# A decoder layer on eight cores: the memory tokens loaded chunk by chunk from GpSimd's queue into half the buffer, and a new order of all work

### Which function is being tuned?

```python
hn = rms_norm(h, attn_norm_g)
q_a, k_a, v_a, c_q, c_kv, k_r, q_m = split(hn @ w_in)
y_a = swa_sink_attention(q_a, k_a, v_a, positions, swa_sinks)   # window 128, 16 heads of 64
q_b, kv_b = rms_norm(c_q) @ w_uq, rms_norm(c_kv) @ w_ukv        # 4 heads, rope part of 64
y_b = mla_causal_attention(q_nope, q_rope, k_nope, k_rope, v_b)
kv_m = rms_norm(mem, mem_norm_g) @ w_mem_kv                     # mem is 256 x 2048
y_m = memory_cross_attention(q_m, k_m, v_m)                     # 4 heads of 128
h = h + concatenate([y_a, y_b, y_m]) @ w_out
fn = rms_norm(h, ffn_norm_g)
out = h + (silu(fn @ w_gate) * (fn @ w_up)) @ w_down            # inner width 5632
```

### Which lines change?

The memory tokens are loaded by GpSimd's queue, one chunk of 128 KB at a time, once the lent place of the high parts is done, and from the fifth chunk on when TensorE is done with the chunk that lay there. Their buffer has two pairs of chunks in place of four and lies wholly in the room of `x_own`. The room after the x buffers is a place for weights from the last `xs` slot on. The two chunks of the first x pair are split, squared and copied apart from each other. The orders of all engines and of the loads are rewritten.

```diff
-XN, MN = 3, 4
+XN, MN = 3, 2
...
-    slot.xs.0 slot.xs.1 slot.xs.2 slot.xs.3 slot.qa.0 slot.xs.4 slot.xs.5 slot.qa.1 slot.qa.2 slot.qa.3
-    slot.qa.4 slot.xs.6 slot.qa.5 slot.qa.6 slot.qa.7 sum.x.0 slot.xs.7 fold.kr slot.cm.0 fold.qa slot.cm.1
...
+    slot.xs.0 slot.xs.1 slot.xs.2 slot.xs.3 slot.xs.4 slot.qa.0 slot.qa.1 slot.qa.2 slot.qa.3 slot.xs.5
+    slot.xs.6 slot.qa.4 slot.qa.5 sum.x.0 slot.qa.6 slot.qa.7 slot.xs.7 slot.cm.0 slot.cm.1 fold.kr turn_v.0
...
+    first_sq.0 first_hi.0 hi.xs.0.0 hi.xs.0.1 first_hi.1 hi.xs.0.3 first_sq.1 hi.xs.0.2 hi.xs.1.0 x_sq.1 x_hi.1
+    hi.xs.1.1 hi.xs.2.0 x_sq.2 x_hi.2 hi.xs.2.1 x_hi.3 x_sq.3 x_hi.4 hi.xs.3.0 hi.xs.3.1 x_sq.4 hi.xs.4.0
...
+    lo.xs.0.0 lo.xs.0.1 first_lo.0 lo.xs.0.2 first_lo.1 lo.xs.0.3 lo.xs.1.0 own.0 x_lo.1 lo.xs.1.1 lo.xs.2.0
...
-    gains first.0 piece.0 piece.1 first.1 piece.2 piece.3 xs.1 x.1 x.2 qa.0 xs.2 x.3 xs.6 xs.3 qa.2 x.4 xs.5
-    xs.4 qa.1 x.5 smalls qa.7 x.6 cm.1 qa.3 cm.6 qa.4 x.7 xs.7 cm.3 qa.6 qa.5 uk.0 cm.2 o1.0 cm.0 uq.1 cm.4
-    gu0.0 o1.2 cm.5 o0.7 cm.7 mem.0 uq.0 o0.6 o1.7 o0.5 o0.3 o1.3 o0.0 uv.0 o1.4 gu0.1 o1.1 causal mem.1 m.6
-    o0.2 o0.1 mem.2 gu0.2 m.1 mem.3 m.0 gu0.3 m.3 m.2 m.5 m.7 gu0.4 o0.4 gu0.5 gu0.6 mem.4 m.4 mem.5 gu0.7 gu1.0
-    gu1.1 mem.6 mem.7 o1.6 o1.5
+    gains first.0 piece.0 piece.1 first.1 piece.2 piece.3 xs.1 x.1 x.2 qa.0 xs.2 xs.3 x.3 xs.6 x.4 cm.3 qa.1
+    xs.4 x.5 xs.5 qa.2 x.6 qa.3 smalls cm.1 x.7 xs.7 o1.0 qa.5 qa.4 cm.6 qa.6 qa.7 uk.0 cm.0 cm.5 cm.2 cm.4 o0.4
+    gu0.0 cm.7 o1.4 o1.2 o1.3 o0.2 uq.0 uq.1 o0.1 gu0.1 o0.6 o0.5 o1.1 o0.7 o0.0 m.1 gu0.2 causal o0.3 gu0.3
+    uv.0 gu0.4 m.0 gu0.5 gu0.6 gu0.7 m.2 o1.7 gu1.0 m.3 m.4 m.7 o1.6 m.5 gu1.1 m.6 o1.5
-                       OWN_PLACE: after_stage("values.5"), X_PLACE: after_stage("values.5"),
+                       OWN_PLACE: after_stage("values.5"), X_PLACE: LAST_X,
...
-        mem_raw, mem_lo = at("mem_raw", [P, 2 * MN, MEM], R2 + 16 * KB), at("mem_lo", [P, 2 * MN, MEM], R2 + 16 * KB, F32R)
...
-        x_own, mem_hi = at("x_own", [P, KC, T], OWN_AT), at("mem_hi", [P, 2 * MN, MEM], OWN_AT, F32R)
-        k_m, v_m = at("k_m", [P, HM, MEM], OWN_AT), at("v_m", [P, MEM // P, HM * P], R2 + 16 * KB)
+        x_own = at("x_own", [P, KC, T], OWN_AT)
+        mem_raw = [at(f"mem_raw{j}", [P, 2, MEM], OWN_AT + (4 * j + 2) * KB) for j in range(MN)]
+        mem_lo = [at(f"mem_lo{j}", [P, 2, MEM], OWN_AT + (4 * j + 2) * KB, F32R) for j in range(MN)]
+        mem_hi = [at(f"mem_hi{j}", [P, 2, MEM], OWN_AT + 4 * j * KB, F32R) for j in range(MN)]
+        k_m, v_m = at("k_m", [P, HM, MEM], OWN_AT), at("v_m", [P, MEM // P, HM * P], OWN_AT + 4 * KB)
...
-        def mem_at(c):
-
-            return c % (2 * MN)
+        def mem_at(tiles, c):
+
+            return tiles[c // 2 % MN][:, c % 2]
...
-                elif r in (OWN_PLACE, X_PLACE):
+                elif r == X_PLACE:
+                    sp.wait_ge(slot_done, LAST_X + 1)
+                elif r == OWN_PLACE:
                     sp.wait_ge(values_done, 4)
...
-                elif kind == "mem":
-                    sp.wait_ge(slot_done, (LAST_X if i < MN else AT["m", i - MN]) + 1)
-                    sp.dma_start(mem_raw[:, mem_at(2 * i):mem_at(2 * i) + 2], dram["memT"][i]).then_inc(mem_in[i], 16)
...
-                    if i == 0:
-                        act.wait_ge(slot_done, max(LAST_OWN, LENT_LAST["mem_hi"]) + 1)
-                        act.wait_ge(sum_done, SUM_END["ckv"])
-                    act.wait_ge(mem_in[i // 2], 16)
-                    A.activation(mem_hi[:, mem_at(i)], mem_raw[:, mem_at(i)], ACT.Copy,
+                    act.wait_ge(mem_in[i], 16)
+                    A.activation(mem_at(mem_hi, i), mem_at(mem_raw, i), ACT.Copy,
                                  scale=gain[:, G_MEM + i:G_MEM + i + 1]).then_inc(mem_hi_done, 1)
                 elif stage == "m_sq":
                     act.wait_ge(mem_in[i], 16)
                     if i == 0:
                         act.wait_ge(values_done, 2)
-                    elif i >= 2:
-                        act.wait_ge(mem_summed, i - 1)
-                    src = mem_raw[:, mem_at(2 * i):mem_at(2 * i) + 2].rearrange("p c q -> p (c q)")
-                    A.activation((msq if i else msum)[:], src, ACT.Square).then_inc(mem_squared, 1)
+                    elif i >= 4:
+                        act.wait_ge(mem_summed, i // 2 - 1)
+                    dst = (msq if i > 1 else msum)[:, i % 2 * MEM:(i % 2 + 1) * MEM]
+                    A.activation(dst, mem_at(mem_raw, i), ACT.Square).then_inc(mem_squared, 1)
+                elif stage == "first_hi":
+                    act.wait_ge(gain_in, 16)
+                    act.wait_ge(x_first[i], 16)
+                    A.activation(xg_hi[:, i], x_sb[:, i], ACT.Copy,
+                                 scale=gain[:, G_ATT + i:G_ATT + i + 1]).then_inc(xg_hi_done, 1)
+                elif stage == "first_sq":
+                    act.wait_ge(x_first[i], 16)
+                    A.activation(xsum[:, i * S:(i + 1) * S], x_sb[:, i], ACT.Square).then_inc(x_squared if i else first_squared, 1)
                 elif stage == "x_hi":
-                    if i == 0:
-                        act.wait_ge(gain_in, 16)
-                    else:
-                        act.wait_ge(x_in[i], 16)
+                    act.wait_ge(x_in[i], 16)
                     for c in (2 * i, 2 * i + 1):
-                        if i == 0:
-                            act.wait_ge(x_first[c], 16)
                         A.activation(xg_hi[:, x_at(c)], x_sb[:, x_at(c)], ACT.Copy,
                                      scale=gain[:, G_ATT + c:G_ATT + c + 1]).then_inc(xg_hi_done, 1)
                 elif stage == "x_sq":
-                    if i:
-                        act.wait_ge(x_in[i], 16)
-                    else:
-                        act.wait_ge(x_first[0], 16)
-                        act.wait_ge(x_first[1], 16)
+                    act.wait_ge(x_in[i], 16)
                     if i >= 3:
                         act.wait_ge(x_summed, i - 2)
-                    dst = xsq[:, i % 2] if i else xsum[:]
                     src = x_sb[:, x_at(2 * i):x_at(2 * i) + 2].rearrange("p c q -> p (c q)")
-                    A.activation(dst, src, ACT.Square).then_inc(x_squared, 1)
+                    A.activation(xsq[:, i % 2], src, ACT.Square).then_inc(x_squared, 1)
...
-                    if name == "mv1":
+                    if name[:2] == "mv":
                         dve.wait_ge(slot_done, LAST_MEM + 1)
                     else:
                         dve.wait_ge(mem_out, MEM_OUT[{"mk0": "mk1", "mk2": "mk3"}.get(name, name)])
-                    dve.wait_ge(slot_done, AT["m", 5] + 1)
+                        dve.wait_ge(slot_done, AT["m", 6] + 1)
...
                 elif stage == "mem_lo":
                     dve.wait_ge(mem_hi_done, i + 1)
-                    dve.wait_ge(mem_squared, i // 2 + 1)
-                    V.scalar_tensor_tensor(mem_lo[:, mem_at(i)], mem_raw[:, mem_at(i)], gain[:, G_MEM + i:G_MEM + i + 1],
-                                           mem_hi[:, mem_at(i)].bitcast(F32), ALU.mult, ALU.subtract).then_inc(mem_split, 1)
+                    dve.wait_ge(mem_squared, i + 1)
+                    V.scalar_tensor_tensor(mem_at(mem_lo, i), mem_at(mem_raw, i), gain[:, G_MEM + i:G_MEM + i + 1],
+                                           mem_at(mem_hi, i).bitcast(F32), ALU.mult, ALU.subtract).then_inc(mem_split, 1)
                 elif stage == "m_add":
                     if i > 1:
                         dve.wait_ge(mem_summed, i - 1)
                     if i < KC // 2:
-                        dve.wait_ge(mem_squared, i + 1)
+                        dve.wait_ge(mem_squared, 2 * i + 2)
                         V.tensor_tensor(msum[:], msum[:], msq[:], ALU.add).then_inc(mem_summed, 1)
...
+                elif stage == "first_lo":
+                    dve.wait_ge(x_squared if i else first_squared, 1)
+                    dve.wait_ge(kept if i else first_kept, 1)
+                    dve.wait_ge(xg_hi_done, i + 1)
+                    V.scalar_tensor_tensor(xg_lo[:, i], x_sb[:, i], gain[:, G_ATT + i:G_ATT + i + 1],
+                                           xg_hi[:, i].bitcast(F32), ALU.mult, ALU.subtract).then_inc(xg_done, 1)
...
-            for j in range(KC // 2):
-                if j:
-                    pool.wait_ge(x_in[j], 16)
-                else:
-                    pool.wait_ge(x_first[0], 16)
-                    pool.wait_ge(x_first[1], 16)
+            for c, done in enumerate((first_kept, kept)):
+                pool.wait_ge(x_first[c], 16)
+                G.tensor_copy(hT[:, c], x_sb[:, c, OWN]).then_inc(done, 1)
+            for j in range(1, KC // 2):
+                pool.wait_ge(x_in[j], 16)
                 G.tensor_copy(hT[:, 2 * j:2 * j + 2], x_sb[:, x_at(2 * j):x_at(2 * j) + 2, OWN]).then_inc(kept, 1)
+
```

(57 more changed lines are left out.)

### Where does the old version spend its time?

The page is one execution under the profiler, slowest core; times in us unless marked ns, Lnnn a source line. Parts: engine busy times, 40 slices in busy tenths (PEclk is TensorE's granted clock), DMA queues, the critical chain, the costliest instruction groups (busy, mean ns, idle before and its releaser), DMA issues.

```text
span 627.6 us, 7189 instructions; the slowest of 8 cores (621.4 to 627.6 us)
## 1 busy us (share of the span) xinstructions
PE 500.8 (80%) x2480; PEld 255.8 (41%) x2480; DVE 142.4 (23%) x269; ACT 124.0 (20%) x214; POOL 7.8 (1%) x28
## 2 busy tenths in 40 slices
PE   1989979997899999799999866666665765667667
PEld 1877545374338788433333211221121211134444
DVE  2554354576153565330000000000000000000000
ACT  3443313654333453220000000000000000000000
POOL 2100000000000000000000000000000000000000
PEclk9999979999799999899999999999999999989989
DMA  7699999998799895899999999999999999999997
GB/s 213 204 303 309 339 336 333 339 333 269 267 326 311 298 308 201 281 323 344 341 343 345 334 324 344 336 348 344 328 340 339 348 340 341 328 335 344 327 354 250
DMA packets 32577, 198.81 MB, mean 317 GB/s; under 512 B 4256, under 2 KB 5408, under 8 KB 10656
## 3 DMA queue, kind: packets, MB, share of 16 engines
q1 hardware_dynamic: 32400, 198.24, 93.9%
q10 hardware_dynamic: 144, 0.13, 0.1%
HBM read 197.83 MB, written 0.52 MB: 316 GB/s over the span
## 4 chain that ended last, share of the span: by engine, by line
PE 42%; SPq 33%; DMA 20%; issue 2%; ACT 2%; DVE 1%; ACTq 0%; DVEq 0%
SPq L578 32%; PE bank L781 19%; DMA raw<-w_down 11%; PE bank L653 4%; DMA raw<-w_own 4%; PE bank L655 4%; PE bank L654 4%; DMA raw<-w_out 2%; DMA x_sb<-xT 2%; PE bank L805 1%; PE bank L692 1%; PE bank L693 1%; PE bank L694 1%; PE bank L891 1%; DMA raw<-w_x 1%
## 5 line engine op out<-in xcount | busy, mean ns | idle before, releaser
L781 PE MATMUL bank<-raw,hg 128*64 128x512 f32 x704 | 162.1, 598 | 48.0 <-DMA raw<-w_gate_up 46.5
L781 PEld LDWEIGHTS bank<-raw,hg 128*64 128x64 f32 x704 | 50.1, 136 | 151.8 <-issue 151.7
L781 PE MATMUL bank<-raw,hid 128*64 128x512 f32 x176 | 42.8, 601 | 24.0 <-DMA raw<-w_down 23.1
L805 PE MATMUL bank<-raw,hid 128*64 128x256 f32 x352 | 45.7, 401 | 19.4 <-DMA raw<-w_down 19.4
L1363 DVE TENSOR_TENSOR w_lo<-raw,w_hi 128x1024 fp32r<-128x1024 f32 (+3 forms) x36 | 37.5, 1045 | 54.0 <-ACT w_hi L1049 54.0
L653 PE MATMUL bank<-xg_hi,w_hi 128*128 128x512 f32 (+1 forms) x96 | 36.3, 378 | 15.3 <-DVE xg_lo L1396 12.7
L1160 ACT ACTIVATE lifted<-bank 128x512 f32<-128x512 f32 (+1 forms) x17 | 10.0, 589 | 185.0 <-PE bank L781 183.5
L1049 ACT ACTIVATE w_hi<-raw 128x1024 fp32r<-128x1024 f32 (+3 forms) x36 | 33.4, 936 | 57.8 <-PE bank L721 26.5
L805 PEld LDWEIGHTS bank<-raw,hid 128*64 128x64 f32 x352 | 30.3, 143 | 35.0 <-issue 28.3
L655 PE MATMUL bank<-xg_hi,w_lo 128*128 128x512 f32 (+1 forms) x96 | 35.6, 371 | 0.0
L654 PE MATMUL bank<-xg_lo,w_hi 128*128 128x512 f32 (+1 forms) x96 | 35.4, 369 | 0.0
(11 more groups left out here) (223 smaller groups left out, 498.3 us busy)
## 6 DMA issues: line engine op xcount, KB each, us to landing
raw<-w_gate_up SPq DMA_DIRECT2D x88, 1024.0 KB, 32.7
raw<-w_down SPq DMA_DIRECT2D x41, 1024.0 KB, 33.6
raw<-w_own SPq DMA_DIRECT2D x16, 1024.0 KB, 19.9
raw<-w_out SPq DMA_DIRECT2D x16, 1024.0 KB, 19.4
raw<-w_mem SPq DMA_DIRECT2D x8, 1024.0 KB, 9.9
raw<-w_x SPq DMA_DIRECT2D x7, 832.0 KB, 11.9
x_sb<-xT SPq DMA_DIRECT2D x7, 512.0 KB, 10.7
raw<-w_down SPq DMA_DIRECT2D x10, 256.0 KB, 19.3
```

The lines of the kernel that those rows point to most:

```text
L781: last = mm(bank[BANK[name]][half * T:(half + 1) * T, 0:width], x[:, c], w[:, o:o + width], start=c == 2 * parts[0], stop=c == 2 * parts[- ...
L805: last = mm(bank[b][half * T:(half + 1) * T, LEFT], hid[:, c], w[:, o:o + BLK // 2], start=c == 0, stop=c == FB * BC - 1)
```

### How fast was the old version?

| | |
|---|---|
| measured time, median of 2 runs | 642.18 us (627.63 to 656.72) |
| time of the profiled execution | 629.29 us |
| its span, slowest core | 627.6 us (cores 621.4 to 627.6) |
| TensorE busy | 500.8 us, 80% |
| VectorE, ScalarE, GpSimd busy | 142.4, 124.0, 7.8 us |
| moved by DMA | 198.81 MB, mean 317 GB/s |

### What was expected?

The weight stream at 335 GB/s was taken to set the end, so only bytes landed before about 267 us count. From 628 us, minus 3 (lent megabyte), minus 2.5 (sync queue), plus 2 (stalls) gave about 624 us, range 612 to 641.

### Faster or slower?

The kernel now needs 0.6% more time.

The changed kernel took 634.84 us in the median of 42 runs, the kernel before 630.74 us in 41 runs beside it. The ratio is 1.006 with a 95% interval of 1.0044 to 1.0076: some 3.8 us slower. Some executions of both kernels take 2 to 4% longer with a lower clock on part of the chip; they are counted in these two medians (and in the 642.18 us of the table before), but not in the ratios, the intervals and the times of the experiments. The profiled execution took 631.05 us, with a span of 629.2 us on its slowest core.

A forecast was written before the change was run, and what follows sets the result against it.

The forecast's parts named there:

- 2 us of stalls: Memory slots, 200 to 250 us: half-deep buffer costs 2 us, since smaller loads on another queue should land sooner.
- strongest way to a slower kernel: Memory slots: half-deep buffer starves TensorE 2 to 3 us at each of six refills; time ends at 640 us.
- The lent megabyte: End of the x buffers: one more megabyte of weights can wait there after the x slots, gaining 3.1 us of stream.
- The sync queue, freed of the memory tokens: Sync queue no longer waits for memory tokens, so brings output weights in time; TensorE waited 154.4 to 168.4 us; gains 2 to 3 us.
- the first chunk's own split: Start of kernel: early split saves about 1 us of TensorE's start, but TensorE soon waits for loads; counted as nothing.
- The bound: From 300 us to the end: weight stream sets the time, DMA engines 98% busy at 335 GB/s, TensorE has slack.
- its border: About 267 us, when buffers stop being full: the change gains or loses only in bytes landed before then.

The follow-up runs named there:

- two experiments: Against the changed kernel: four-pair memory buffer, room after x buffers lent only after memory values, 640.07 us; half-deep buffer with that room equally late, 645.28 us.

### Why was the prediction wrong?

It forecast 624 us, slightly faster than before (it started from 628 us); the changed kernel took 634.84 us against 630.74 us, 0.6% slower (ratio 1.006, 1.0044 to 1.0076). The direction came out wrong because one cost was put at a quarter of its size and two gains were counted that the runs do not show.

**The main cause: the half-deep memory buffer starves TensorE. The forecast's cost for it was mis-sized.** The forecast charged 2 us of stalls, on the ground that smaller loads on another queue would land sooner. They landed after 6.9 us in the median, where the pairs had taken 7.6 us, and with two pairs in place of four a refill had to land, be split by ScalarE and VectorE, and be ready within little more than one slot of 5 to 6 us. TensorE's stretch of memory slots grew from 53.0 to 66.2 us on the slowest core, 8.3 us idle and 4.9 us at a lower granted clock, and from 53.0 to 63.4 us in the median of the cores. With the buffer four pairs deep again, the orders and queues as changed and the tokens loaded as early, the stretch took 53.7 us and the kernel 627.46 us; the same kernel with two pairs took 62.8 us for the stretch and 635.65 us in all. Depth costs 8.2 us, four times the 2 us charged. The forecast had named this as the strongest way to a slower kernel, 2 to 3 us at each of six refills and 640 us in the end. The waits came at three places, of 2.3, 3.9 and 2.2 us, and the time rose less because a lead stood against them.

**The queue for the refills is not the reason.** With the refills on ScalarE's queue the time was the same (ratio 1.0062, 1.0025 to 1.0099). In the changed kernel a refill landed after 7.0 us in the median while the weight stream ran at 326 GB/s, and two landed after 3.6 us in the median when it ran at 100 GB/s.

**The lent megabyte: this step failed.** The forecast put it at 3.1 us, a megabyte of stream at 335 GB/s. Without the early place the half-deep kernel has a ratio to before of 1.006 (1.0035 to 1.0084), with it 1.006 (1.0044 to 1.0076): nothing measurable, where 3.1 us would be 0.005. Whether the place would be worth something beside a four-pair buffer was not tried. The reading that fits the traces, argued and not shown apart, is that the stream stands still with full places until TensorE moves on, so that what counts is how far TensorE is when the stream fills up for good; by then, after the memory values, the kernel before had that place as well. The loss of stream time only moved, from before 200 us to the stretch from 220 to 267 us, where it went from 10.0 to 20.0 us.

**The sync queue, freed of the memory tokens: this step failed too.** The forecast counted 2 to 3 us for it, because TensorE was thought to wait 14 us for an output weight and the queue would bring it in time. The row "13.81 DMA raw<-w_out" was misread: it is the time of a transfer on the chain, most of it while TensorE worked (9.3 of the 13.8 us); TensorE's own waits for that weight came to 1.2 us. Nor was the queue freed: it had waited 17.3 us for memory slots ahead of the tokens and 26.3 us for their places, and now waited 57.3 us for their places.

**The rewritten orders were counted at nothing, and a lead went with them.** TensorE reached the memory slots at 186.2 instead of 199.7 us on the slowest core, 13.5 us earlier, and 7.7 us earlier in the median of the cores (185.0 against 192.6 us). On the slowest core the stream ran at 328 to 339 GB/s from 120 to 200 us, where it had 290 to 321. That this lead is worth something is shown by the four-pair kernel with the changed orders and queues, 0.9922 of the kernel before (0.9893 to 0.9951), some 4.9 us faster. How it divides among the orders, the queue and the first chunk's own split was not tried.

**A small cost that was not seen.** The memory values now lie where the last memory tokens were, so their copies wait for the last memory slot, and the new order of VectorE has them ahead of one pair of keys that the scores need. TensorE waited 2.1 us for the squares of those keys. With that one copy put first the wait was gone and the ratio was 1.0032 (1.0007 to 1.0058) instead of 1.006, about 1.8 us; the intervals overlap, so a gain in time is likely but not shown.

**The bound held, its border did not.** From 300 us on the stream runs at 335 GB/s in both kernels, as forecast. But the forecast let everything be decided by the bytes that land before 267 us, and on the slowest core the changed kernel had moved no fewer by then (294 against 292 GB/s); it fell behind from 267 to 300 us, at 301 instead of 334 GB/s, while TensorE was 3.3 us later at the feed-forward part. The four-pair kernel begins that part 8.6 us earlier than the changed one in the median of the cores, and its ratio is lower by 0.0138, some 8.7 us.

The balance in the median of the cores is then: TensorE comes 7.7 us earlier to the memory slots, the half-deep buffer takes 10.4 us, the copy order some 2 us more, and the lent place that the shallow buffer made room for gives nothing. TensorE reaches the feed-forward part 3.3 us later, and the kernel is 3.8 us slower.

### What carries over to other kernels?

A prefetch buffer's depth is judged by what one refill costs from issue to the finished split, against the compute time of what is left in the buffer, with the landing read from the loaded stream and not from the size of the transfer. Here that was 7 us beside the full stream, and a landing seen while the stream stood still (2.7 us at the least) would have misled. Room taken from such a buffer and given to a stream that is already held back by full places can cost the pace of the engine that empties them. Where engines work in order, look at what stands behind a wait: here one late chunk of tokens also held the split of the next weights, and in two experiments a late first chunk held a softmax of another stage. And look at all cores: the slowest one alone gave a lead of 13.5 us, the median of the eight 7.7 us.

### What did the runs show of the hardware that was not expected?

Beside the weight stream a transfer of 128 KB landed after 7.0 us in the median from GpSimd's queue (326 GB/s in that stretch) and after 7.0 us from ScalarE's, while pairs of twice the size had taken 7.6 us on the sync queue: neither the half size nor an otherwise empty queue made it quick. When the stream had stood still, the same transfer from GpSimd's queue landed after 3.6 us in the median, 2.7 us at the least. The Trainium skill, page "DMA: Bandwidth & Descriptors", section "Queues, rings and completion order", has each DMA engine take turns between the queues that have work, a packet at a time; the equal landings from two queues do not contradict it, but no run here shows the turns themselves.

In the changed kernel's memory slots the granted clock was at its lower level for 6.8 us around the end of a stall of 3.9 us and for some 3 us behind one of 2.2 us, so that 8.3 us of idle time made the stretch 13.2 us longer.
